# One place for an addition: the crossed part of a spectrum batch is added behind the next batch's multiplication

**Trace summary.** The page is one execution under the profiler, slowest core; times in us unless marked ns, Lnnn a source line. Parts: engine busy times, 40 slices in busy tenths (PEclk is TensorE's granted clock), DMA queues, the critical chain, the costliest instruction groups (busy, mean ns, idle before and its releaser), DMA issues. The chain is left out here.

```text
span 3533.6 us, 46366 instructions
## 1 busy us (share of the span) xinstructions
PE 3072.7 (87%) x18124; PEld 2824.7 (80%) x18124; DVE 1825.9 (52%) x2242; ACT 913.5 (26%) x1808; POOL 779.5 (22%) x386
## 2 busy tenths in 40 slices
PE   5499999873788888848956899999999998999997
PEld 1399999432788888847955799999999997999997
DVE  5854551296465655555127655555555554433333
ACT  3511101571444444433014100111101102322222
POOL 4521221262111221243124122222222210000000
PEclk8599999986899999968977999999999999999998
DMA  4212212444001011023232101111111013332232
GB/s 148 89 56 74 74 56 81 154 160 166 28 26 54 26 53 52 13 84 127 103 110 66 44 34 46 49 49 47 45 49 49 30 49 115 119 97 71 71 98 65
DMA packets 108444, 258.67 MB, mean 73 GB/s; under 512 B 13823, under 2 KB 81679, under 8 KB 93905
## 3 DMA queue, kind: packets, MB, share of 16 engines
q1 hardware_dynamic: 108340, 257.28, 21.1%
HBM read 182.60 MB, written 74.65 MB: 73 GB/s over the span
## 5 line engine op out<-in xcount | busy, mean ns | idle before, releaser
L1598 DVE SCALAR_TENSOR_TENSOR ffn_hidden<-grid,params,ffn_hidden 128x2048 f32<-128x2048 f32 x176 | 453.9, 2579 | 24.6 <-DVE ffn_hidden L1595 0.2
L1762 PE MATMUL down_banks<-down_h_hi,down_hi 128*128 128x272 f32 x1408 | 406.8, 289 | 18.0 <-DVE down_h_lo L1814 15.9
L1762 PE MATMUL down_banks<-down_h_hi,down_lo 128*128 128x272 f32 x1408 | 406.9, 289 | 0.0
L1762 PE MATMUL down_banks<-down_h_lo,down_hi 128*128 128x272 f32 x1408 | 405.3, 288 | 0.0
L366 PE MATMUL gate_bank<-xh,up_w_hi 128*128 128x448 f32 (+1 forms) x880 | 318.9, 362 | 17.5 <-ACT grid L1564 16.9
L366 PE MATMUL factor_bank<-xh,up_w_hi 128*128 128x448 f32 (+1 forms) x880 | 320.2, 364 | 0.3 <-DVE xl L235 0.3
L366 PE MATMUL factor_bank<-xh,up_w_lo 128*128 128x448 f32 (+1 forms) x880 | 316.2, 359 | 0.0
L366 PE MATMUL gate_bank<-xh,up_w_lo 128*128 128x448 f32 (+1 forms) x880 | 315.7, 359 | 0.0
L366 PE MATMUL factor_bank<-xl,up_w_hi 128*128 128x448 f32 (+1 forms) x880 | 315.2, 358 | 0.0
L366 PE MATMUL gate_bank<-xl,up_w_hi 128*128 128x448 f32 (+1 forms) x880 | 314.6, 357 | 0.0
L366 PE MATMUL in_banks<-xh,in_w_hi 128*128 128x448 f32 (+1 forms) x800 | 292.0, 365 | 0.3 <-DVE xl L235 0.3
(11 more groups left out here) (243 smaller groups left out, 6133.7 us busy)
## 6 DMA issues: line engine op xcount, KB each, us to landing
hidden_ff_dram<-ffn_hidden SPq DMA_DIRECT2D x22, 1088.0 KB, 4.7
down_h<-hidden_ff_dram SPq DMA_DIRECT2D x176, 136.0 KB, 2.1
up_w_whole<-w_up_in SPq DMA_DIRECT2D x44, 512.0 KB, 4.0
pre_dram<-in_result SPq DMA_DIRECT2D x20, 1088.0 KB, 4.8
wada_late<-w_ada_late_in SPq DMA_DIRECT2D x16, 1024.0 KB
in_w_whole<-w_in_in SPq DMA_DIRECT2D x20, 512.0 KB, 5.2
decay<-decay_in SPq DMA_DIRECT2D x4, 2176.0 KB, 9.0
hy_gates<-pre_dram SPq DMA_DIRECT2D x8, 1088.0 KB, 5.1
```

What stands on the lines that cost most here:

```text
L1598: last = nc.vector.scalar_tensor_tensor(out=y, in0=window, scalar=weight, in1=y, op0=ALU.mult, op1=ALU.add)
L1762: last = pe.matmul(banks[:, m, :DOWN_W], w[:, k, cols], v[:, k % 2], start=(k == 0 and j == 0), stop=(k == KF - 1 and j == 2))
```

**Old kernel.**

| what | before |
|---|---|
| time, median of 3 runs | 3539.03 us (3531.47 to 3542.65) |
| profiled execution, its own time | 3535.44 us |
| its span in the trace | 3533.6 us |
| TensorE busy | 3072.7 us (87%) |
| VectorE busy | 1825.9 us (52%) |
| ScalarE busy | 913.5 us (26%) |
| GpSimd busy | 779.5 us (22%) |
| additions of the changed kind | 64, the first at 949.7 us, the last at 1519.6 us |
| GpSimd's products (L1304) | 64, mean 1517 ns |

**Task.**

```python
def fft_long_conv(u, k_f, bias):
    L = u.shape[1]
    U = jnp.fft.rfft(u, n=2 * L, axis=1)
    y = jnp.fft.irfft(U * k_f[None], n=2 * L, axis=1)[:, :L]
    return y + u * bias.astype(jnp.float32)
...
    z = x1 * fft_long_conv(v, k_f[:, 0], p['hy_bias'][0])
    z = x2 * fft_long_conv(z, k_f[:, 1], p['hy_bias'][1])
```

**Change tried.** In the stage "second" VectorE multiplies batch j first and then adds the crossed part of batch j-1. The last batch of a turn's eight is multiplied, batch 6 is added, and batch 7 is added behind it. The other engines' work, their waits and the two slots stay as they are.

```diff
                         dve.wait_ge(swap_ready, turn * 8 + j + 1)
                         nc.vector.tensor_tensor(flat4(spectrum_p[:, 4 * j:4 * j + 4]), bank, flat4(f_re[:, 4 * j:4 * j + 4]),
                                                 ALU.mult).then_inc(out[stage], 1)
-                        dve.wait_ge(out[stage], turn * 8 + j + 1)
-                        dve.wait_ge(cross_ready, turn * 8 + j + 1)
-                        nc.vector.tensor_tensor(spectrum_p[:, 4 * j:4 * j + 4], spectrum_p[:, 4 * j:4 * j + 4],
-                                                swapped[:, j % 2], ALU.add).then_inc(slots_ready, 1)
+                        for i in ([j - 1] if j else []) + ([j] if j == 7 else []):
+                            dve.wait_ge(out[stage], turn * 8 + i + 1)
+                            dve.wait_ge(cross_ready, turn * 8 + i + 1)
+                            nc.vector.tensor_tensor(spectrum_p[:, 4 * i:4 * i + 4], spectrum_p[:, 4 * i:4 * i + 4],
+                                                    swapped[:, i % 2], ALU.add).then_inc(slots_ready, 1)
```

**Predicted.** The prediction took a ring through the exchanged copy's two slots as the bound; the change would end each turn about 4 us later, about 32 us over eight turns, less a little for slack: 3569 us, range 3555 to 3581 us.

**Outcome.** Run time went up by 1.2%.

The changed kernel takes 3575.97 us (median of 4 runs, 3574.40 to 3582.88); the kernel before, run beside it, took 3535.25 us (median of 4; the 3539.03 us known before the change was the median of the first three of these). The ratio is 1.0119, 95% interval 1.0092 to 1.0146: slower by 40.7 us.

What follows compares the result with a forecast made beforehand.

Steps and rivals of the forecast that it cites:

- the closed ring of one batch: In the new order, addition j waits for multiplication j+1, its exchange, and the slot freed by addition j-1; 2.8 us a batch.
- One batch takes one whole round, 2.8 us instead of 1.93 us: Each batch: addition 0.69, hand-off 0.10, exchange 1.20, hand-off about 0.07, multiplication 0.68, about 0.04 to the addition.
- GpSimd's product fits beside this round: In each batch of a turn, GpSimd's multiplication runs alongside the 2.8 us round; no extra time was counted for it.
- Other VectorE work fits into the idle stretches and gives back 0.8 us a turn: Filter batches and the context product, done in VectorE's idle stretches, give back some 0.8 us a turn.
- A turn's eighth addition ends about 4 us later: Per turn: 5.1 us from first to seventh addition, first about 1.1 later, eighth about 1.2 closer, some 0.8 given back.
- Filter work does not absorb it: After each turn, VectorE's filter copy directly follows the eighth addition, so the about 4 us stays; eight turns give about 32.
- The old turn is bound by the ring through its two slots: Before the change, addition, exchange, GpSimd's product and next addition through one slot take 3.86 us for two batches, 1.93 for one.
- The other side: VectorE only loses its wait for GpSimd, 3513 us: If slots were mostly free in time, the additions lose at most 25.8 us of waiting; chance 0.04 for faster by over 0.3%.
- The rival, that the stretched additions alone make the kernel slower: Set up for the experiments: additions overlapping GpSimd's products stretch from 0.69 to 1.25 us, 25 us in all; no chance given.

**Why the prediction was right.**

The forecast was slower, 3569 us, with a range of 3555 to 3581 us; 3575.97 us lies inside it. The main cause of the measured outcome is the closed ring of one batch: in the new order, VectorE adds batch j only behind the multiplication of batch j+1, that multiplication waits for ScalarE's exchange of batch j+1 (its copy into one of the two slots of `swapped`), and the exchange waits for the slot which the addition of batch j-1 frees. With a third slot, which opens this ring and leaves every engine's order as it is, the changed kernel fell from 3575.97 to 3523.86 us; the kernel before got nothing from a third slot (3536.42 against 3536.38 us). With GpSimd's product all but taken away from both, so that no addition is stretched, the change still cost 46.0 us (3546.41 against 3500.38 us).

- *One batch takes one whole round, 2.8 us instead of 1.93 us.* The mechanism was right; one term was too small. The round measured 3.19 us. The addition was put at 0.69 us, its length in most turns of the kernel before, but in the changed kernel most additions take 1.25 us, because they start while GpSimd's product of the next batch runs. With GpSimd's product cut to 16 of 512 elements the same round was 2.61 us, so 3.19 us is 2.61 us for the ring and 0.58 us for the stretch of the addition beside the product. The other terms were put 0.17 us too long together, mostly because the addition no longer waits for the multiplication just ahead of it: it starts 0.61 us behind that multiplication's start, where 0.72 us was counted.
- *GpSimd's product fits beside this round.* As a dependency it does: in the second turn it ends at 1044.80 us, far ahead of the addition that needs it. As a neighbour it does not: it holds up the addition of the batch before. I had looked only at who waits for the product's result. This is the step that was mis-sized. With the small product the changed kernel took 3546.41 us, 29.6 us less. The price could have been read beforehand: in the last turn of the kernel before, four additions ran beside a product and took 0.85 to 1.78 us, which is why the mean of all 64 was 745 ns and not about 690.
- *Other VectorE work fits into the idle stretches and gives back 0.8 us a turn.* It gave back about 2.5 us. In the kernel before, the context product (VectorE's work for the 128 context tokens, done between two batches of a turn) widened one distance between additions from 1.93 to 4.35 us; in the changed kernel it adds nothing to the turn, six rounds of 3.19 us being the 19.09 us from the first to the seventh addition. It now falls into VectorE's wait for the exchange, and its own additions are hardly stretched any more (mean 334 ns instead of 874 ns).
- *A turn's eighth addition ends about 4 us later.* It was 5.3 us (first multiplication to last addition 23.3 us against 18.0 us). In the second turn the first addition started 2.39 us behind the first multiplication instead of 1.41 us (0.98 us more, forecast 1.1), the seventh followed the first by 19.09 us instead of 13.99 us (5.10 us more; forecast 5.1 less 0.8), and the turn ended 1.86 us behind the seventh addition's start instead of 2.61 us (0.75 us less, forecast 1.2). The 5.10 us is 7.6 us for longer rounds less the 2.5 us given back.
- *Filter work does not absorb it.* It held but for a little. The eight turns grew by 42.4 us together; from the first multiplication of the first turn to the last addition of the last the trace grew by 39.4 us, and the kernel by 40.7 us.
- *The old turn is bound by the ring through its two slots.* This premise was only half right. Its distance of 1.93 us between additions was read from the trace and holds, but with a third slot a turn of the old order still took 17.8 us instead of 18.0 us: the additions were stretched in place of the wait.
- *The other side: VectorE only loses its wait for GpSimd, 3513 us.* It did lose the wait (25.8 us to nothing), but the idle time moved to the multiplication, which waited 64.1 us for the exchange, 10.7 us before. The gain was there to be had only where slots are free in time: with three slots the new order took 3523.86 us, 12.6 us less than the old order with three slots.

That the time came out only 7 us from the point forecast is in part luck. The ring was foreseen, but without the stretch it costs less than was counted: with GpSimd's product cut, so that the additions took the 0.69 us that the forecast gave them, a turn of the changed kernel was 1.6 us longer than one of the kernel before and not 4 us, and the kernel took 3546.41 us, below the forecast's range. The stretch, which the forecast left out, made up for that. The forecast also started from 3539.03 us, so it foresaw 30 us more, and 40.7 us was measured.

The rival, that the stretched additions alone make the kernel slower, fell twice. With three slots the additions were still stretched (994 ns against 745 ns before), and the kernel was faster than before. With the product cut on both sides, additions at 682 and 692 ns, the change still cost 46.0 us. In the changed kernel the stretch costs 29.6 us because it lies in the ring; but the old order paid 36.0 us for the same product, mostly as a wait. So the stretch mostly takes the place of a cost that was there before.

One link of the ring was not tried: VectorE's wait for the exchange ahead of its multiplication. The Trainium skill, "PSUM — Partial Sum Buffer", section "PSUM bank collisions raise a hardware error", says that two engines may not read one bank in the same partitions at once, so that wait keeps ScalarE and VectorE apart; no run here shows this.

**What to carry to other kernels.**

Before work is moved one batch back in an engine's order, write down the ring: who frees the slot, who waits for it, and whether the engine that frees it now waits, by its own order, for something that needs the slot. Here moving the addition one batch back needed one slot more than before: with two slots this order took 3575.97 us, with three 3523.86 us, and the third slot alone brought nothing. And take the price of an operation from a row in which its neighbours run as they will run after the change.

**What the hardware showed that I had not expected.**

- An addition on VectorE with both inputs in SBUF takes 0.69 us and GpSimd's product of the same size 1.27 us, and whichever started second was held up. In the kernel before, an addition came first (1031.85 us) and the product took 1.70 us; in the changed kernel the product came first and stayed at 1.27 us, while the addition took 1.25 us and ended 0.54 us behind it. An addition that started as a product was starting (1502.94 us) took 1.78 us. VectorE's multiplication, which reads one input from PSUM, stayed at 0.69 us although the product ran beside it for all but its first 0.05 us. Rows of the kernel before, from its second and its last turn:

```profile
1031.85 0.69 DVE L1334 TENSOR_TENSOR hy_by_slot<-hy_by_slot,hy_swapped 128x512 f32<-128x512 f32 x1 [0.64 <-POOL hy_swapped L1304]
1031.98 1.70 POOL L1304 TENSOR_TENSOR hy_swapped<-hy_swapped,filter_im 128x512 f32<-128x512 f32 x1 [0.23 <-ACT hy_swapped L1265]
...
1501.57 2.61 POOL L1304 TENSOR_TENSOR hy_swapped<-hy_swapped,filter_im 128x512 f32<-128x512 f32 x2 [20.04 <-ACT hy_swapped L1265]
...
1502.94 1.78 DVE L1334 TENSOR_TENSOR hy_by_slot<-hy_by_slot,hy_swapped 128x512 f32<-128x512 f32 x1 [0.73 <-POOL hy_swapped L1304]
```

- This agrees with the Trainium skill, "SBUF — State Buffer", section "Who interferes with whom": a VectorE instruction with two SBUF inputs contends with a GpSimd instruction that reads SBUF, by an exclusive lock, and the order of issue decides who is blocked. In these rows the one behind lost a little less than the time that the first still ran: the product 0.43 of 0.56 us, the addition 0.56 of 0.71 us.
- Taking nearly all of GpSimd's product away from the kernel before gained 36.0 us (3536.38 - 3500.38), more than the 25.8 us for which VectorE waited for it. Some of the product's cost stood in no wait: VectorE's idle time ahead of the additions fell by 24.5 us (26.7 to 2.2), and its busy time by another 10.6 us (1825.9 to 1815.3), most of it in the context additions, which fell from 874 to 292 ns.
